# Up projection in groups of four gates and their four values, with silu once per group

## The diff under test

The order of the blocks becomes four gates, then their four values (the last group of a panel has two of each), and the host packs the weight tiles in that order. Silu runs once per group, over its four gates, as soon as the taps of the last gate are done; the product of a pair follows the taps of its value. The four buffers that held a gate and a value together become a ring of five gate buffers and one of three value buffers, so the space stays the same. The addition of the two columns carried over from the panel before, once per pair over both halves, now runs once per block. The two buffers that the down projection borrows from the gate buffers move by one place.

```diff
@@ -39,7 +39,7 @@
 ZB, WB, AVB = 0, 2, 4
 DENSE = (5, 6, 7)
 NU, NL, NP, NA, NSQ = 4, 3, 2, 2, 3
-NG = 4
+NG, NV = 5, 3
 NTAP = 62
 WIN_COLS = ((256, 384, 0, 128), (512, 640, 768, 896), (1536, 1664, 1792, 1920), (2048, 2176, 2304, 2432),
             (1024, 1152, 1280, 1408))
@@ -313,27 +313,25 @@
     l = q // 4
     p.add("hfix", q=q)
     need = p.n_h
-    batch = []
-    for gg in range(11):
-        n = p.take("up", l, gg)
-        for pi in range(2):
-            g = 2 * gg + pi
-            for which in range(2):
-                s = p.slot()
-                p.jobs[n].last = s
-                p.h_last = s
-                p.add("up", q=q, g=g, which=which, pi=pi, job=n, slot=s, need=need, xl=p.n_xl)
-                p.flush()
-                p.late_bank = s.bank
-                p.late = [("taps", dict(q=q, g=g, which=which, slot=s))]
-                if which == 1:
-                    batch.append(g)
-                    if len(batch) == 2:
-                        p.late.append(("silu", dict(q=q, gs=tuple(batch))))
-                        for b in batch:
-                            p.late.append(("mult", dict(q=q, g=b, down=p.down.get(q - 1) if b == 0 else None)))
-                        batch = []
-                yield 8
+    order = []
+    for b in range(0, 22, 4):
+        gs = tuple(range(b, min(b + 4, 22)))
+        order += [(g, 0, gs) for g in gs] + [(g, 1, gs) for g in gs]
+    for e, (g, which, gs) in enumerate(order):
+        if e % 4 == 0:
+            n = p.take("up", l, e // 4)
+        s = p.slot()
+        p.jobs[n].last = s
+        p.h_last = s
+        p.add("up", q=q, g=g, which=which, i=e % 4, e=44 * q + e, job=n, slot=s, need=need, xl=p.n_xl)
+        p.flush()
+        p.late_bank = s.bank
+        p.late = [("taps", dict(q=q, g=g, which=which, e=44 * q + e, slot=s))]
+        if which == 0 and g == gs[-1]:
+            p.late.append(("silu", dict(q=q, gs=gs, e=44 * q + e)))
+        if which == 1:
+            p.late.append(("mult", dict(q=q, g=g, e=44 * q + e, down=p.down.get(q - 1) if g == 0 else None)))
+        yield
     p.flush()
 
 
@@ -611,7 +609,8 @@
     lt = [alloc("lt%d" % i, [128, 2, 512], F16) for i in range(NL)]
     pt = [alloc("pt%d" % i, [128, 2, 512], F32) for i in range(NP)]
     at = [alloc("at%d" % i, [128, 2, 512], BF16) for i in range(NA)]
-    gv = [alloc("gv%d" % i, [128, 2, 512], F32) for i in range(NG)]
+    gb = [alloc("gb%d" % i, [128, 512], F32) for i in range(NG)]
+    vb = [alloc("vb%d" % i, [128, 512], F32) for i in range(NV)]
     halo = alloc("halo", [128, 2, 22, 2], F32)
     hfix = alloc("hfix", [128, 2, 22, 2], F32)
     hc = alloc("hc", [128, 2, 542], F32)
@@ -643,7 +642,7 @@
 
     def xl(q, n):
 
-        return gv[(22 * q + 18 + n % 2) % NG][:, 0, :]
+        return gb[(22 * q + 17 + n % 2) % NG][:, :]
 
     def wview(n):
         job = jobs[n]
@@ -877,7 +876,7 @@
                 if not head:
                     pe.wait_ge(h_ready, f["need"])
                 take(s)
-                c = 256 * f["which"] + 128 * f["pi"]
+                c = 128 * f["i"]
                 for k in range(8):
                     if head:
                         pe.wait_ge(h_ready, f["need"] - 7 + k)
@@ -1042,8 +1041,9 @@
                 q, g, which, s = f["q"], f["g"], f["which"], f["slot"]
                 n = 22 * q + g
                 ch = g + 22 * which
-                if n >= NG:
-                    act.wait_ge(mul_done, n - NG + 1)
+                ring, bufs = ((NG, gb), (NV, vb))[which]
+                if n >= ring:
+                    act.wait_ge(mul_done, n - ring + 1)
                 if g == 0 and which == 0:
                     act.wait_ge(hfix_done, q + 1)
                 if q and g < 2 and which == 0:
@@ -1051,15 +1051,14 @@
                 act.wait_ge(bank_full[s.bank], s.full)
                 act.activation(out=halo[:, which, g, :], in_=bank(s.bank)[:, 510:512],
                                func=AF.Copy).then_inc(t0_done, 1)
-                act.activation(out=gv[n % NG][:, which, :], in_=bank(s.bank), func=AF.Identity,
+                act.activation(out=bufs[n % ring][:, :], in_=bank(s.bank), func=AF.Identity,
                                scale=pv(q, PV_FW + 3 * ch + 2), bias=pv(q, PV_FB + ch)).then_inc(t0_done, 1)
 
             def silu(f):
+                act.wait_ge(tap_done, 3 * (f["e"] + 1))
                 for g in f["gs"]:
                     n = 22 * f["q"] + g
-                    act.wait_ge(tap_done, 5 * n + 5)
-                    act.activation(out=gv[n % NG][:, 0, :], in_=gv[n % NG][:, 0, :],
-                                   func=AF.Silu).then_inc(silu_done, 1)
+                    act.activation(out=gb[n % NG][:, :], in_=gb[n % NG][:, :], func=AF.Silu).then_inc(silu_done, 1)
 
             do = {"setup": setup, "normsq": normsq, "rs": rs_row, "win": win, "ct1": ct1, "ct4": ct4, "ct5": ct5, "sg1": sg1,
                   "sg5": sg5, "yc0": yc0, "zu": zu, "zl": zl, "w": w, "ycev": ycev, "up": up, "silu": silu}
@@ -1261,7 +1260,7 @@
 
                 q = f["q"]
                 if q:
-                    dve.wait_ge(tap_done, 5 * 22 * q)
+                    dve.wait_ge(tap_done, 3 * 44 * q)
                     dve.wait_ge(t0_done, 2 * 44 * q)
                 if q % 4 == 0:
                     dve.memset(hfix[:, :, :, :], 0.0).then_inc(hfix_done, 1)
@@ -1278,21 +1277,21 @@
                 q, g, which, s = f["q"], f["g"], f["which"], f["slot"]
                 n = 22 * q + g
                 ch = g + 22 * which
-                dst = gv[n % NG]
-                dve.wait_ge(t0_done, 2 * (44 * q + 2 * g + which) + 2)
-                dve.scalar_tensor_tensor(out=dst[:, which, 1:512], in0=bank(s.bank)[:, 0:511],
-                                         scalar=pv(q, PV_FW + 3 * ch + 1), in1=dst[:, which, 1:512], op0=ALU.mult,
+                e = f["e"]
+                dst = vb[n % NV] if which else gb[n % NG]
+                dve.wait_ge(t0_done, 2 * e + 2)
+                dve.scalar_tensor_tensor(out=dst[:, 1:512], in0=bank(s.bank)[:, 0:511],
+                                         scalar=pv(q, PV_FW + 3 * ch + 1), in1=dst[:, 1:512], op0=ALU.mult,
                                          op1=ALU.add).then_inc(tap_done, 1)
-                dve.wait_ge(tap_done, 5 * n + 2 * which + 1)
-                dve.scalar_tensor_tensor(out=dst[:, which, 2:512], in0=bank(s.bank)[:, 0:510],
-                                         scalar=pv(q, PV_FW + 3 * ch), in1=dst[:, which, 2:512], op0=ALU.mult,
+                dve.wait_ge(tap_done, 3 * e + 1)
+                dve.scalar_tensor_tensor(out=dst[:, 2:512], in0=bank(s.bank)[:, 0:510],
+                                         scalar=pv(q, PV_FW + 3 * ch), in1=dst[:, 2:512], op0=ALU.mult,
                                          op1=ALU.add).then_inc(tap_done, 1)
-                dve.wait_ge(tap_done, 5 * n + 2 * which + 2)
-                if which:
-                    if g == 0:
-                        dve.wait_ge(hfix_done, q + 1)
-                    dve.tensor_tensor(out=dst[:, :, 0:2], in0=dst[:, :, 0:2], in1=hfix[:, :, g, :],
-                                      op=ALU.add).then_inc(tap_done, 1)
+                dve.wait_ge(tap_done, 3 * e + 2)
+                if g == 0:
+                    dve.wait_ge(hfix_done, q + 1)
+                dve.tensor_tensor(out=dst[:, 0:2], in0=dst[:, 0:2], in1=hfix[:, which, g, :],
+                                  op=ALU.add).then_inc(tap_done, 1)
                 dve.engine_nop().then_inc(bank_free[s.bank], 1)
 
             def down(f):
@@ -1346,10 +1345,10 @@
                     for i in (3, 4):
                         pool.wait_ge(kept[i], 16)
                 pool.wait_ge(silu_done, n + 1)
-                pool.wait_ge(tap_done, 5 * n + 5)
+                pool.wait_ge(tap_done, 3 * (f["e"] + 1))
                 if f["down"]:
                     wait_filled(pool, f["down"])
-                pool.tensor_tensor(out=actb[:, f["g"], :], in0=gv[n % NG][:, 0, :], in1=gv[n % NG][:, 1, :],
+                pool.tensor_tensor(out=actb[:, f["g"], :], in0=gb[n % NG][:, :], in1=vb[n % NV][:, :],
                                    op=ALU.mult).then_inc(mul_done, 1)
 
             do = {"setup": setup, "cast": cast_step, "clamp": clamp, "mult": mult}
@@ -1430,7 +1429,7 @@
             def xlload(f):
                 n = f["n"]
                 sp.wait_ge(x_stored, 16 * f["xst"])
-                sp.wait_ge(mul_done, 22 * f["q"] + 20)
+                sp.wait_ge(mul_done, 22 * f["q"] + 19)
                 if n >= 2:
                     sp.wait_ge(xl_stored[n % 2], 16 * (n // 2))
                 sp.dma_start(out=xl(f["q"], n), in_=xs_d[f["q"] % 4][:, f["m"], :]).then_inc(xl_landed[n % 2], 16)
@@ -1503,8 +1502,10 @@
         for g in range(2):
             t_out[l, g] = tile_of(w_out[l], np.arange(512 * g, 512 * g + 512))
         for g in range(11):
-            a = np.arange(256 * g, 256 * g + 256)
```

(5 more changed lines are left out.)

## The program it belongs to

```python
h = rmsnorm(x, g_ffn[l])
up = causal_dwconv(h @ w_up[l], ffn_conv_w[l], ffn_conv_b[l])   # 1024 -> 5632 columns, 3 taps along the sequence
gate, val = jnp.split(up, 2, axis=-1)                            # 2816 columns each
x = x + (jax.nn.silu(gate) * val) @ w_down[l]
```

## Baseline

| | before |
|---|---|
| time, median of 3 | 2837.74 us |
| profiled execution: time / span of the slowest core | 2846.9 us / 2845.3 us |
| TensorE busy | 2138.1 us (75%) |
| ScalarE busy | 1692.1 us (59%) |
| VectorE busy | 1622.6 us (57%) |
| GpSimd busy | 581.1 us (20%) |
| granted TensorE clock, mean of the eight cores | 0.879 to 0.890 |
| chain that ended last, by engine | TensorE 41%, ScalarE 16%, VectorE 15%, issue 13%, DMA 11% |

### One profiled run, no edit

How to read it: one execution, slowest core, us unless ns; L and a number is a source line. 1 busy time by engine, 2 the same in 40 slices (tenths; PEclk the granted TensorE clock), 3 DMA queues, 4 the chain that set the end, 5 groups by cost and what they waited for, 6 DMA issues and landing times.

```text
span 2845.3 us, 36492 instructions; the slowest of 8 cores (2818.9 to 2845.3 us)
## 1 busy us (share of the span) xinstructions
PE 2138.1 (75%) x9312; PEld 855.1 (30%) x9312; DVE 1622.6 (57%) x2301; ACT 1692.1 (59%) x2535; POOL 581.1 (20%) x552
## 2 busy tenths in 40 slices
PE   6568757587778878677777877798777887877786
PEld 2223223232233323223323423243222332322332
DVE  3546742276744757433774477548673576743572
ACT  2535655266775768764465357656677568976461
POOL 0201212022321223221021012211222113322120
PEclk8568888798899989899899989899899998999898
DMA  9978998864324212123422532252213421223443
GB/s 181 138 175 152 176 151 156 198 146 142 90 87 148 104 75 75 41 86 129 158 75 92 197 134 75 76 184 104 104 65 102 137 90 60 70 67 123 148 183 120
DMA packets 54869, 342.39 MB, mean 120 GB/s; under 512 B 6576, under 2 KB 7472, under 8 KB 30256
## 3 DMA queue, kind: packets, MB, share of 16 engines
q1 hardware_dynamic: 51696, 290.77, 30.3%
q0 software_dynamic: 2976, 49.29, 13.5%
HBM read 346.32 MB, written 87.03 MB: 152 GB/s over the span
## 4 chain that ended last, share of the span: by engine, by line
PE 41%; ACT 16%; DVE 15%; issue 13%; DMA 11%; POOL 2%; SPq 1%; DVEq 1%; ACTq 0%; another core or an unknown queue 0%; POOLq 0%
PE ps L884 12%; PE ps L895 9%; PE ps L786 4%; DVE gv L1287 4%; DVE gv L1283 4%; DMA xs<-gv 4%; ACT u L1015 3%; PE ps L868 3%; DMA wb<-s_up 3%; ACT lt L1023 3%; ACT pt L1031 2%; PE ps L761 2%; PE ps L841 2%; PE ps L818 2%; PE ps L837 2%
## 5 line engine op out<-in xcount | busy, mean ns | idle before, releaser
L884 PE MATMUL ps<-h,wb 128*128 128x512 bf16 x2816 | 747.6, 417 | 254.7 <-DVEq L1296 170.9
L1340 POOL TENSOR_SCALAR u<-u 128x1024 f32<-128x1024 f32 (+2 forms) x320 | 321.7, 1005 | 1594.8 <-ACT u L1015 1594.8
L1250 DVE TENSOR_TENSOR at<-u,pt 128x1024 bf16<-128x1024 f32 (+2 forms) x320 | 345.0, 1080 | 375.3 <-ACT pt L1031 351.5
L884 PEld LDWEIGHTS ps<-h,wb 128*128 128x128 bf16 x2816 | 276.9, 104 | 683.4 <-issue 457.6
L1031 ACT ACTIVATE pt<-ps 128x1024 f32<-128x1024 f32 (+2 forms) x320 | 287.0, 897 | 254.5 <-PE ps L841 251.4
L1162 DVE SCALAR_TENSOR_TENSOR acc<-hc,pvec,acc 128x512 f32<-128x512 f32 x480 | 381.1, 842 | 5.7 <-DVE gv L1287 5.7
L1283 DVE SCALAR_TENSOR_TENSOR gv<-ps,pvec,gv 128x511 f32<-128x511 f32 x352 | 262.7, 746 | 135.9 <-ACT gv L1054 119.3
L895 PE MATMUL ps<-actb,wb 128*128 128x512 bf16 x1408 | 330.8, 394 | 12.6 <-POOL actb L1352 12.3
L1352 POOL TENSOR_TENSOR actb<-gv 128x512 bf16<-128x512 f32 x176 | 231.7, 1334 | 519.0 <-ACT gv L1061 320.6
L1023 ACT ACTIVATE lt<-u 128x1024 f16<-128x1024 f32 (+2 forms) x320 | 296.3, 926 | 56.0 <-POOL u L1340 55.5
L1015 ACT ACTIVATE u<-ps 128x1024 f32<-128x1024 f32 (+2 forms) x320 | 284.3, 889 | 4.5 <-PE ps L824 4.5
(11 more groups left out here) (89 smaller groups left out, 1781.0 us busy)
## 6 DMA issues: line engine op xcount, KB each, us to landing
wb<-s_up SPq DMA_DIRECT2D x88, 1024.0 KB, 4.9
wb<-s_down SPq DMA_DIRECT2D x64, 704.0 KB, 4.6
wb<-s_in SPq DMA_DIRECT2D x35, 1024.0 KB, 6.8
s_up<-w_up POOLq DMA_DIRECT2D x22, 1024.0 KB, 18.9
xp<-x SPq DMA_DIRECT2D x8, 2048.0 KB, 17.6
wb<-s_out SPq DMA_DIRECT2D x16, 1024.0 KB, 5.3
xp<-xs SPq DMA_DIRECT2D x8, 2048.0 KB, 9.5
xs<-xp SPq DMA_DIRECT2D x7, 2048.0 KB, 7.1
```

The costliest lines, as they stand in the source:

```text
L884: ins = pe.matmul(bank(s.bank), lhsT=wv[:, k, c:c + 128], rhs=h[:, k, :], start=(k == 0), stop=(k == 7))
L1250: dve.tensor_tensor(out=at[t.n % NA][:, :, t.c0:512], in0=u[t.n % NU][:, :, t.c0:512], in1=pt[t.n % NP][:, :, t.c0:512], op=ALU.mult).then ...
L1340: pool.tensor_scalar(out=ap, in0=ap, scalar1=U_MAX, scalar2=0.0, op0=ALU.min, op1=ALU.max).then_inc(u_ok, 1)
```

## Forecast, written ahead of the run

No single engine was taken as full: TensorE, VectorE and ScalarE pass work round in a ring in the up stages. 2838 - 30 (loads) + 7 (additions) - 4 (panel end) gave about 2811 us, range 2775 to 2846 us.

## On the chip

The kernel now needs 1.7% more time.

The kernel became slower: 2890.52 us (median of four runs, 2886.38 to 2906.3) against 2840.98 us (median of four, the three of the kernel before above and one of 2868.2 us), a ratio of 1.0167 with a 95% interval of 1.0118 to 1.0215.

The account below looks back on a forecast made before the run.

Parts of the forecast that it names:

- loads saved: ScalarE's table switches for silu: about 35 loads in and nearly as many out should go, some 87 us, 30 us of it gained.
- small additions added: On VectorE: 176 more small additions of 164 ns, 29 us busy, partly replacing a wait for the tap before; charged 7 us.
- a shorter end of the panel: At a panel's end no silu lies behind the last value any more, worth perhaps 4 us in the last panel.
- The loads' share: ScalarE's table loads in the up stages: 60 us of 171 us on the chain, 35%, taken to set the end.
- ScalarE stands ahead of VectorE's taps: In the up stages, TensorE waits 170.9 us for VectorE's taps; ScalarE writes the first tap before them, in strict order.
- The way to the other side: Strongest case for slower: 1.3 us in each of 48 batches, 62 us against 30 saved, about 2867 us; slower given 0.14.
- a long hold of ScalarE: Four silus behind a load hold ScalarE 3.8 us in one piece instead of 2.5 us, so that banks fill up.
- the fourth value waiting for the first product in a ring of three: With three value buffers, the fourth value's first tap waits for the first product; part of the 62 us case for slower.

## Review

### Why the prediction was wrong

**The main cause: one wait in front of four silus.** The kernel before waited pair by pair: the first silu of a batch needed only the first pair, so the load of silu's function table and that silu could run while VectorE was still at the second pair. The change put a single wait, for the taps of the last of four gates, ahead of the whole batch. ScalarE takes its instructions in order, so the load, the silus and behind them the evictions (ScalarE's step that empties a bank) stood until VectorE was done: 64.0 us of new waiting in 35 places, and in one group of the timeline 5.5 us without an eviction. With each silu waiting for its own gate, and nothing else changed, the ratio to the kernel before went from 1.0167 (1.0118 to 1.0215) to 1.0032 (0.9994 to 1.0071), TensorE's waits for free banks from 203.6 to 174.5 us, and the pause in that group from 5.5 to 3.4 us. That edit takes back 38 of the 47 us (13 to 63 us by the ends of the two intervals); the rest cannot be told from zero.

**Where the forecast failed on the new wait.** The prediction counted loads saved, small additions added and a shorter end of the panel, and came to 2811 us. It had no term for the wait. The line of the diff that moves the wait out of the loop was there to be read, and the clue was in the profile before: ScalarE sat idle for 1.4 us ahead of silu's loads and for 22.3 us ahead of the silus behind them, which says that the loads ran before the wait. The forecast was 27 us less, and 47 us more were measured; of these 74 us the wait is 38, and the other 36 are the forecast gain of 27 us, of which none was measured, and 9 us that cannot be told from zero.

**The loads' share was right, the saving was not.** The prediction put 35% of the time of table loads on the path that sets the end. With silu replaced by a copy in the kernel before, 142 of 175 loads went and the time fell by 66 us, 36% of their 182 us. That the two agree so closely is partly luck: 35% was scaled up from five loads in one stretch of 112 us, and on the whole chain of that execution the loads at silu and at the attention's Exp hold 51.6 of 171 us, 30%. Two things went wrong from there. The loads fell by 52 and not by 68: silu's own fell by 33, about as forecast, but the loads that switch back fell by 19 and not by nearly as many (20 fewer at Exp, 6 fewer at the norms, 7 more at another line). And the share did not stay: with each silu waiting for its own gate, the 90 loads tied to silu cost 80 us (61 to 100), no less than the 66 us (61 to 72) that 142 cost before. 52 loads at the old 0.46 us would have been 24 us of gain; none was measured.

**Why fewer loads cost no less.** The traces with copies in place of silu account for it. In the kernel before, ScalarE stands 118.0 us ahead of the copies, and 23.7 us ahead of silus and their loads: 94 us of the loads ran where it would have waited for VectorE anyway. In the new order, each silu with its own wait, the same two numbers are 25.3 and 5.5 us: only 20 us are hidden. So the load time that is not hidden there went from 182 - 94 = 88 us for 142 loads to 90 x 1.283 - 20 = 95 us for 90. The change took away 67 us of loads, and with them 74 us of the waiting under which loads had run: in the new order that wait comes once in four silus, with the load and three silus ahead of it. The eight cores agree (110 to 118 and 24 to 27 us before, 19 to 25 and 4 to 6 us in the new order), but this is a reckoning from traces: no run changed that wait alone.

**What stays open.** Whether silus two at a time in the new order would hide more of their loads was not tried. The piece of four passes is not by itself the burden: with copies in place of silu, four at a time (0.9749, 0.9719 to 0.9779) and two at a time (0.9787, 0.975 to 0.9824) cannot be told apart.

**VectorE's added work was charged 7 us, and no cost was measured.** Its busy time rose by 67 us, about 30 us of that from the 176 more additions. Leaving out as many, those for gates, gave 1.0185 against 1.0167 with the long wait in place, and 1.0022 against 1.0032 without it; a cost of 7 us would be within these intervals. The prediction had said that ScalarE stands ahead of VectorE's taps when TensorE waits for a bank, but gave that no price: the edit of ScalarE's waits alone cut TensorE's waits on VectorE's release from 203.6 to 174.5 us, with VectorE's busy time as it was (1689.5 and 1688.4 us).

**The way to the other side was half right.** The prediction named a long hold of ScalarE, 3.8 us in one piece, as the strongest way to slower, with 2867 us (its terms, 2838 - 30 + 62, give 2870). A long hold it was, but in the group shown it was 5.5 us, 2.09 us of them the new wait, and a load and four silus without that wait end at 1.0032 of the kernel before. The other half, the fourth value waiting for the first product in a ring of three, is not seen: the profile shows only TensorE waiting for a product, once, 11.8 us.

**The end of a panel.** The silu taken from behind the last value was put at 4 us in the last panel. From the last eviction to the end, median over the cores, the last panel went from 68.8 to 66.4 us: 2.4 us.

### What to carry to other kernels

When operations on an in-order engine are gathered into one batch, keep each one's own wait: a single wait for the last input drags the table load and all that stands behind the batch with it, here for 38 us. Price a switch of tables by an experiment that removes it without touching the schedule, and do not multiply that price by the count of another schedule: 142 loads cost 66 us in one order, 90 cost 80 us in the other. Ask of each load that is to go whether the engine would have waited there without it; if so, little is won. A wait on an engine's release says who came last, not who was slow; look at what that engine waited for before giving it a term in the sum.

### What the hardware showed besides

VectorE's passes over two operands in SBUF stretch when GpSimd works at the same time, and passes that take one operand from a PSUM bank do not. In the timeline of the changed kernel with each silu waiting for its own gate, VectorE and GpSimd:

```profile
1459.82 1.42 DVE L1161 SCALAR_TENSOR_TENSOR acc<-hc,pvec,acc 128x512 f32<-128x512 f32 x2
...
1464.84 2.43 DVE L1161 SCALAR_TENSOR_TENSOR acc<-hc,pvec,acc 128x512 f32<-128x512 f32 x2
1465.01 1.71 POOL L1351 TENSOR_TENSOR actb<-gb,vb 128x512 bf16<-128x512 f32 x1 [10.46 <-DVE vb L1293]
...
1470.87 0.75 DVE L1283 SCALAR_TENSOR_TENSOR vb<-ps,pvec,vb 128x511 f32<-128x511 f32 x1
1471.03 1.28 POOL L1351 TENSOR_TENSOR actb<-gb,vb 128x512 bf16<-128x512 f32 x1 [0.57 <-DVE vb L1293]
```

Two passes of the long convolution take 1.42 us alone and 2.43 us beside a product, which itself takes 1.71 and not 1.28 us; a tap from a bank takes 0.75 us either way. Over the eight cores of this run, passes of the long convolution that GpSimd overlapped for at least 0.63 us took 1456 ns on average (653 of them) and those it did not overlap 744 ns (2480); for the taps it is 746 and 747 ns. The Trainium skill, "SBUF — State Buffer", section "Who interferes with whom", says that a VectorE instruction with two SBUF inputs contends with a GpSimd instruction that reads SBUF, and one with at most one SBUF input, outside the 2-port perf modes, does not; the trace agrees. In the changed kernel such overlaps were more frequent (565 such passes over the eight cores before, 657 after, and the mean of the convolution's pass rose from 842 to 874 ns), yet with copies in place of silu and each copy waiting for its own gate it is no slower than the kernel before with the same copies (0.9749 and 0.9766).
